# Weight units between attention steps: the two token halves alternate product by product

## The chip, the cores and the metric

One core of one Trainium2 chip runs the whole program. The metric is the device time of one execution in microseconds, as the median of several runs; one more execution was taken with the hardware profiler on. Five engines work side by side: TensorE (PE; its weight loads are listed apart as PEld), VectorE (DVE), ScalarE (ACT), GpSimd (POOL) and SyncE (SP). Each runs its own instructions strictly in the order written in the program, and they wait for each other through semaphores.

## The reference, cut to what matters

One layer of a decoder trunk is computed for a prompt of 512 tokens and a sample group of 32 tokens that share the weights. The input projection makes all queries, keys, values and gate inputs; three kinds of heads use them; then come an output projection and an MLP, each with a layer norm.

```python
z = h @ w_in                                   # 1024 -> 2816 columns
qa, ka, va, qb, kb, vb, uc, vc = jnp.split(z, splits, axis=-1)
o_a = moba_attention(...)                      # 6 heads x 64, softmax over chosen key blocks, ALiBi
o_b = stick_breaking_attention(...)            # 6 heads x 64, sigmoids and a running product
o_c = chunk_spatial_gating(uc, vc, w_s, b_s)   # gate in chunks of 128
h = layer_norm(DEEPNORM_ALPHA * h + mixed @ w_out, ln1_g, ln1_b)
f = jnp.square(jax.nn.relu(h @ w_ff1)) @ w_ff2
h = layer_norm(DEEPNORM_ALPHA * h + f, ln2_g, ln2_b)
```

The change lies in `h @ w_in`, in the part that is computed while the prompt's attention runs.

## The kernel before, in words

The 544 tokens lie along the free axis, so a product has 128 weight columns as its stationary operand and tokens as its moving one. The tokens are cut into two halves, half 0 with 256 and half 1 with 288 columns (`WIDE`). Values are kept as a high and a low part, and every product is made three times: high weights with high tokens, high weights with low tokens, low weights with high tokens (`product`, its matmul in L1639).

A weight unit is 128 columns of `w_in` with all 1024 rows: 8 row tiles x 3 passes x 2 halves = 48 products. There are 22 units in the input projection. Units 0 to 2 are computed ahead. The 19 units 3 to 21 are cut into eight groups of six products each (`in_unit(u, c)`, c from 0 to 7), and the 152 groups are spread among the attention steps: three of them in each step.

The attention of the prompt runs in six passes, one for each pair of heads: passes 1 to 3 with softmax, passes 4 to 6 stick-breaking. A pass has eight items (four query blocks x two heads; the code counts them as s = 0 to 7, and so does the text), and a pass holds 24 groups, which are three units: the query, key and value columns of the next pass. So a unit ends, and the next one begins, at three places of a pass: between the second and third group of item 2, between the first and second group of item 5, and behind the third group of item 7, where the next pass begins.

The sums of half 0 lie in bank 0 of `acc`, those of half 1 in bank 1. There is one such pair for all units, so a unit's first product into a bank has to wait until the old sums there have been read. ACT reads half 0 (`read_half`, L808 to L818), DVE reads half 1 (`read_half`, L1176 to L1186); each read waits for `half_done`, which the last product of a half raises, and raises `acc_act` or `acc_dve`, for which PE waits.

Before the change the four groups c = 0 to 3 make half 0 and the groups 4 to 7 half 1:

```python
if c == 0:
    pe.wait_ge(lo_done, u + 1)
    if u:
        pe.wait_ge(acc_act, u)
if c == 4 and u:
    pe.wait_ge(acc_dve, u)
hf = c // 4
product(w_hi, w_lo, u % RING, cols, h_hi, h_lo, range(KT), acc[:, hf, 0:WIDE[hf]], hf,
        slice(6 * (c % 4), 6 * (c % 4 + 1)))
```

The order on ACT and DVE is written out by hand. ACT reads half 0 of the three units of a pass in the items 1, 3 and 6, DVE reads half 1 in the items 2, 5 and 7. Around these reads stand, on ACT: the probabilities of each item (`probs`; line L860 for softmax, L856 and L863 for stick-breaking), the copy of the turned probabilities (L883), the high parts of q for the next pass in item 4 (`stack_q_hi`, L830, four instructions) and of k in item 6 behind the read (`stack_k_hi`, L837, two). On DVE: a row maximum and a scaling in each softmax item (L1217 to L1228), a scan and a product in each stick-breaking item (L1239, L1243), the low parts of q in item 4 (L1196, four instructions, each pair waiting for ACT's high parts) and of k in item 6 (L1203, two), and in item 2, ahead of the read, the copy of the samples' new keys and values (`kv_new`, L1267), which waits for two transposes on PE (L1766). PE's score products of the next pass (L1718 to L1724) wait for k's high and low parts. The MLP later in the program has a routine of its own (`both_halves`, L2000) and two pairs of banks that take turns.

Of the kernel before, what the change touches and what calls it, by code (L numbers as in the profile page):

```python
# [36 lines left out]
KT = D_MODEL // P  # L37
# [7 lines left out]
WIDE = (T - CUT, CUT)  # L45
# [29 lines left out]
RING = 4  # L75
# [10 lines left out]
def tile_cols(t):  # L86
    return SAMPLES if t == QT else slice(NS + P * t, NS + P * (t + 1))
# [16 lines left out]
def hybrid_layer(nc, x_prompt, x_sample, weights, cache_k_a, cache_v_a, cache_k_b, cache_v_b,  # L104
# [14 lines left out]
    with ExitStack() as ctx:  # L119
        def sb(name, shape, dt=F32, to=None):  # L120
            return (to or ctx).enter_context(nc.sbuf_tensor(name, shape, dt))

        def sem(name):
            return ctx.enter_context(nc.semaphore(name))
# [3 lines left out]
        h_hi = sb("h_hi", [P, KT, T], F32R)  # L128
        h_lo = sb("h_lo", [P, KT, T], F32R)
# [3 lines left out]
        w_hi = sb("w_hi", [P, RING, KT * P], F32R)  # L133
        w_lo = sb("w_lo", [P, RING, KT * P], F32R)
# [104 lines left out]
        acc = ctx.enter_context(nc.psum_tensor("acc", [P, 4, 512], F32))  # L239
# [13 lines left out]
        def ident(r):  # L253
            return c_("ident", r, 0, r)
# [23 lines left out]
        half_done = sem("half_done")  # L278
        acc_act, acc_dve = sem("acc_act"), sem("acc_dve")
# [155 lines left out]
        def halves(hf):  # L435

            return (slice(CUT, T), slice(0, CUT))[hf]
# [1169 lines left out]
        def _(pe):  # L1607
# [23 lines left out]
            def product(wh, wl, slot, cols, hi, lo, ks, out, hf, part=slice(None), fresh=True):  # L1631


                work = [(k, pas) for k in range(len(ks)) for pas in range(3)]
                for k, pas in work[part]:
                    w = (wh, wh, wl)[pas]
                    x = (hi, lo, hi)[pas]
                    last = k == len(ks) - 1 and pas == 2
                    mm = pe.matmul(out, w[:, slot, cols(k)], x[:, ks[k], halves(hf)],  # L1639
                                   start=(fresh and k == 0 and pas == 0), stop=last)  # L1640
                    if last:
                        mm.then_inc(half_done, 1)

            def cols(k):
                return slice(P * k, P * (k + 1))

            def in_unit(u, c):

                if c == 0:
                    pe.wait_ge(lo_done, u + 1)  # L1650
                    if u:
                        pe.wait_ge(acc_act, u)
                if c == 4 and u:
                    pe.wait_ge(acc_dve, u)
                hf = c // 4
                product(w_hi, w_lo, u % RING, cols, h_hi, h_lo, range(KT), acc[:, hf, 0:WIDE[hf]], hf,
                        slice(6 * (c % 4), 6 * (c % 4 + 1)))

            def first_unit(u, q):

# [134 lines left out]
            for n in range(ITEMS + 4):  # L1795
                i, s = divmod(n, 8)
                if n < ITEMS:
                    if s == 0:
                        pe.wait_ge(acc_act, 3 * i + 2)
                        pe.wait_ge(acc_dve, 3 * i + 2)  # L1800
                    scores(n)
                for uc in fill[3 * n:3 * n + 1]:
                    in_unit(*uc)
                if 2 <= n < ITEMS + 2:
                    turn_probs(n - 2)
                if n == ITEMS + 1:
                    s_scores(0)
                if n == ITEMS + 2:
                    s_scores(1)
                for uc in fill[3 * n + 1:3 * n + 2]:  # L1810
                    in_unit(*uc)
                if n >= 4 and n % 4 == 2:
                    values(n - 5)
                    values(n - 3)
                if n < ITEMS and s < 3:
                    turn_kv(i, s)
                for uc in fill[3 * n + 2:3 * n + 3]:
                    in_unit(*uc)
# [50 lines left out]
            for t in range(QT):  # L1869
                for ct in range(2):  # L1870
                    mm = pe.transpose(acc[:, t // 2, W_C * (t % 2) + P * ct:W_C * (t % 2) + P * (ct + 1)],
                                      z_c[:, 2 + ct, tile_cols(t)], ident(P))
            mm.then_inc(vt_ready, 1)
            for ct in range(2):
                mm = pe.transpose(s_bank[1][0:NS, P * (2 + ct):P * (3 + ct)], z_c[:, 2 + ct, SAMPLES], ident(P))
# [240 lines left out]
            for j in range(2):  # L2116
                pe.matmul(acc[:, 2 + j, :], y_rows[:, :], gb[:, 512 * j:512 * (j + 1)], start=False,
                          stop=True).then_inc(y_gained, 1)
# [110 lines left out]
```

## Time and profile before

| | |
|---|---|
| median of 3 runs | 698.24 us (698.01 to 699.11) |
| the profiled execution | 697.22 us, its span 695.4 us |
| PE busy | 682.0 us, 98% of the span, 5643 matmuls and as many weight loads |
| DVE, ACT, POOL busy | 362.9, 265.4, 341.1 us |
| the stage that the change touches | about 37 to 214 us of the span |

Busy time of an engine is the time in which it had an instruction under way. Matmuls overlap, so their durations in a timeline are longer than the distance between their starts; the cost of a product is read from the starts. A timeline row has the start in us, the duration in us, engine, line and operation, out<-in, and in square brackets the idle time before it with what ended that.

### The profile page before, as it was taken

The page shows a single profiled execution, that of the slowest core. Times are in us where ns is not written, and L with a number is a line of the kernel's source. Part 1 is how long each engine was busy: PE and PEld are TensorE (multiplying, and loading weights), DVE is VectorE, ACT ScalarE, POOL GpSimd, SP SyncE. Part 2 cuts the span into 40 slices and gives each one's busy share as a digit, 9 for nine tenths or more (in the row PEclk, how much of TensorE's full clock was granted, in tenths as well). Part 3 has the DMA queues.
Part 4 walks back from the last instruction along what each step waited for, and adds up shares of the span by engine and source line. Part 5 has one row for each costly group of instructions (what it writes and reads, how often), then busy time and mean ns, then how long its engine had stood idle before and what let it go on. Part 6 is the DMA issues. An engine that isn't in the chain of part 4 may idle for free.

```text
span 695.4 us, 13894 instructions
## 1 busy us (share of the span) xinstructions
PE 682.0 (98%) x5643; PEld 656.1 (94%) x5643; DVE 362.9 (52%) x710; ACT 265.4 (38%) x512; POOL 341.1 (49%) x438
## 2 busy tenths in 40 slices
PE   8999999999999999999999999999999999999996
PEld 5989999999997589999999999999999999999995
DVE  7745646576655546589633524525325335245246
ACT  6866666777656334552222112212112112122112
POOL 4554233444444034407964645545545556455437
PEclk9999999999999999999999999999999999999998
DMA  7362231321448922102232222222222222322303
GB/s 242 100 213 73 82 92 61 91 84 49 137 165 278 345 75 92 62 32 91 90 124 78 83 94 82 91 91 92 91 91 89 95 65 88 94 90 91 122 1 129
DMA packets 34005, 73.66 MB, mean 106 GB/s; under 512 B 3988, under 2 KB 19380, under 8 KB 33942
## 3 DMA queue, kind: packets, MB, share of 16 engines
q1 hardware_dynamic: 26822, 68.88, 30.1%
q10 hardware_dynamic: 6864, 3.90, 1.9%
q8 instruction: 45, 0.74, 0.4%
q14 instruction: 18, 0.15, 0.1%
q0 software_dynamic: 256, 0.00, 0.0%
HBM read 67.16 MB, written 5.60 MB: 105 GB/s over the span
## 4 chain that ended last, share of the span: by engine, by line
PE 89%; DVE 3%; ACT 2%; DMA 2%; SPq 2%; issue 1%; POOL 0%; ACTq 0%; DVEq 0%
PE acc L2000 48%; PE acc L1639 29%; PE o_bank L1747 2%; PE acc L1733 1%; PE t_bank L1733 1%; DMA k_t<-cache_k_b 1%; DMA xin<-x_prompt 1%; PE acc L1763 1%; ACT xin L752 1%; SPq L542 1%; PE s_bank L1723 1%; DMA w_raw<-weights 1%; PE s_bank L1722 1%; PE s_bank L1719 0%; PE s_bank L1720 0%
## 5 line engine op out<-in xcount | busy, mean ns | idle before, releaser
L629 POOL TENSOR_TENSOR w_lo<-w_raw,w_hi 128x256 fp32r<-128x256 f32 x352 | 280.2, 827 | 301.4 <-ACT w_hi L731 301.4
L731 ACT ACTIVATE w_hi<-w_raw 128x1024 fp32r<-128x1024 f32 x88 | 92.9, 1057 | 161.1 <-PE acc L2000 132.5
L1639 PE MATMUL acc<-h_hi,w_hi 128*128 128x288 f32 (+1 forms) x416 | 129.2, 311 | 1.7 <-DVE h_lo L1142 1.1
L1639 PE MATMUL acc<-h_lo,w_hi 128*128 128x288 f32 (+1 forms) x416 | 119.6, 288 | 0.0
L1639 PE MATMUL acc<-h_hi,w_lo 128*128 128x288 f32 (+1 forms) x416 | 119.5, 287 | 0.0
L1564 DVE TENSOR_TENSOR res<-res,acc 128x256 f32<-128x256 f32 x112 | 43.9, 433 | 104.2 <-PE acc L2000 104.2
L2000 PE MATMUL acc<-h_hi,w_lo 128*128 128x256 f32 x448 | 92.3, 288 | 0.0
L2000 PE MATMUL acc<-m_hi,w_lo 128*128 128x256 f32 x448 | 92.3, 288 | 0.0
L2000 PE MATMUL acc<-m_hi,w_hi 128*128 128x256 f32 x448 | 92.3, 287 | 0.0
L2000 PE MATMUL acc<-h_hi,w_hi 128*128 128x256 f32 x448 | 92.3, 287 | 0.0
L2000 PE MATMUL acc<-h_lo,w_hi 128*128 128x256 f32 x448 | 92.2, 287 | 0.0
L2000 PE MATMUL acc<-m_lo,w_hi 128*128 128x256 f32 x448 | 92.2, 287 | 0.0
L1639 PEld LDWEIGHTS acc<-h_hi,w_hi 128*128 128x128 f32 x416 | 78.4, 189 | 4.9 <-DVE h_lo L1142 2.3
L1639 PEld LDWEIGHTS acc<-h_lo,w_hi 128*128 128x128 f32 x416 | 78.6, 189 | 0.3
L1639 PEld LDWEIGHTS acc<-h_hi,w_lo 128*128 128x128 f32 x416 | 78.1, 188 | 0.0
L2000 PEld LDWEIGHTS acc<-m_lo,w_hi 128*128 128x128 f32 x448 | 72.0, 188 | 0.0
L2000 PEld LDWEIGHTS acc<-h_lo,w_hi 128*128 128x128 f32 x448 | 71.9, 188 | 0.0
L2000 PEld LDWEIGHTS acc<-m_hi,w_hi 128*128 128x128 f32 x448 | 71.7, 188 | 0.0
L2000 PEld LDWEIGHTS acc<-h_hi,w_hi 128*128 128x128 f32 x448 | 71.7, 188 | 0.0
L2000 PEld LDWEIGHTS acc<-h_hi,w_lo 128*128 128x128 f32 x448 | 71.7, 188 | 0.0
L2000 PEld LDWEIGHTS acc<-m_hi,w_lo 128*128 128x128 f32 x448 | 71.7, 188 | 0.0
L1066 ACT ACTIVATE relu<-acc 128x256 f32<-128x256 f32 x28 | 10.8, 386 | 120.4 <-PE acc L2000 120.4
(280 smaller groups left out, 1121.0 us busy)
## 6 DMA issues: line engine op xcount, KB each, us to landing
w_raw<-weights SPq DMA_DIRECT2D x94, 512.0 KB, 3.4
k_t<-cache_k_a SPq DMA_DIRECT2D x16, 192.0 KB, 4.1
k_t<-cache_k_b SPq DMA_DIRECT2D x16, 192.0 KB, 4.2
v_pg<-cache_v_a SPq DMA_DIRECT2D x8, 192.0 KB, 4.2
v_pg<-cache_v_b SPq DMA_DIRECT2D x8, 192.0 KB, 4.2
k_t<-cache_v_b SPq DMA_DIRECT2D x8, 192.0 KB, 4.4
y_prompt<-y_n SPq DMA_DIRECT2D x6, 256.0 KB, 2.1
xin<-x_prompt SPq DMA_DIRECT2D x4, 256.0 KB, 3.8
```

The costliest lines, as they stand in the source:

```text
L542: sp.dma_start(values_of(gi, b4, pg), value_pages[y][pages[PAGES * (4 * grp + b4) + pg]]).then_inc(values_sem(gi, b4)[0], 16)
L629: op = pool.tensor_tensor(w_lo[:, slot, part], w_raw[:, stage, part], w_hi[:, slot, part].bitcast(F32), ALU.subtract)
L731: act.activation(w_hi[:, slot, :], w_raw[:, stage, :], ACT.Copy).then_inc(hi_done, 1)
L752: act.activation(xin[0:r, t, cols], xin[0:r, t, cols], ACT.Identity, bias=x_sh[0:r, t:t + 1], scale=x_rs[0:r, t:t + 1]).then_inc(x_norm, 1)
L1066: act.activation(relu[:, j, halves(0)], acc[:, 2 * (j % 2), 0:WIDE[0]], ACT.Relu).then_inc(acc_act, 1)
L1564: dve.tensor_tensor(res[:, m, halves(hf)], res[:, m, halves(hf)], acc[:, 2 * (m % 2) + hf, 0:WIDE[hf]], ALU.add).then_inc(acc_dve, 1)
L1639: mm = pe.matmul(out, w[:, slot, cols(k)], x[:, ks[k], halves(hf)], start=(fresh and k == 0 and pas == 0), stop=last)
L1722: pe.matmul(out[:, 0:L], q[:, 0, :], k, start=True, stop=False)
L1723: pe.matmul(out[:, 0:L], q[:, 1, :], k, start=False, stop=False)
L1733: mm = pe.transpose(pt_bank(n)[:, P * kb:P * (kb + 1)], prob[:, n % 3, P * kb:P * (kb + 1)], ident(P))
L1747: mm = pe.matmul(o_bank[r, P * t:P * (t + 1)], v_tok[i % 2][:, kb, r], prob_t[hh][:, t * (t + 1) // 2 + kb, :], start=(kb == 0), stop=(kb ...
L2000: mm = pe.matmul(acc[:, at + hf, 0:WIDE[hf]], (w_hi, w_hi, w_lo)[pas][:, slot, cols(k)], (hi, lo, hi)[pas][:, ks[k], halves(hf)], start=(k ...
```

## The change

`in_unit` no longer calls `product`. A group is now one row tile with its three passes, and in each pass a product for half 0 is followed by the same weights' product for half 1. The waits for both reads stand before the first product of a unit, and both halves raise `half_done` with the last two products of the unit.

```diff
                 if c == 0:
                     pe.wait_ge(lo_done, u + 1)
-                    if u:
-                        pe.wait_ge(acc_act, u)
-                if c == 4 and u:
+                    pe.wait_ge(acc_act, u)
                     pe.wait_ge(acc_dve, u)
-                hf = c // 4
-                product(w_hi, w_lo, u % RING, cols, h_hi, h_lo, range(KT), acc[:, hf, 0:WIDE[hf]], hf,
-                        slice(6 * (c % 4), 6 * (c % 4 + 1)))
+                for w, x, pas in ((w_hi, h_hi, 0), (w_hi, h_lo, 1), (w_lo, h_hi, 2)):
+                    last = c == KT - 1 and pas == 2
+                    for hf in range(2):
+                        mm = pe.matmul(acc[:, hf, 0:WIDE[hf]], w[:, u % RING, cols(c)], x[:, c, halves(hf)],
+                                       start=(c == 0 and pas == 0), stop=last)
+                        if last:
+                            mm.then_inc(half_done, 1)
```

The order of the instructions changes on PE alone; ACT, DVE and SP keep theirs. On PE, in item 5 of the second pass, the end of one unit and the start of the next stood before as follows (`h_hi`, `h_lo` are the tokens, `w_hi`, `w_lo` the weights, the two L1733 are the transposes of an item's probabilities; behind "waits" are the semaphores):

```order
L1639 MATMUL acc<-h_hi,w_hi 128x288
L1639 MATMUL acc<-h_lo,w_hi 128x288
L1639 MATMUL acc<-h_hi,w_lo 128x288
L1733 MATMUL acc<-cst,prob 128x128 [waits pt_read,p_scaled]
L1733 MATMUL acc<-cst,prob 128x128
L1639 MATMUL acc<-h_hi,w_hi 128x256 [waits acc_act,lo_done]
L1639 MATMUL acc<-h_lo,w_hi 128x256
L1639 MATMUL acc<-h_hi,w_lo 128x256
```

The same place on PE now:

```order
L1656 MATMUL acc<-h_lo,w_hi 128x288
L1656 MATMUL acc<-h_hi,w_lo 128x256
L1656 MATMUL acc<-h_hi,w_lo 128x288
L1735 MATMUL acc<-cst,prob 128x128 [waits pt_read,p_scaled]
L1735 MATMUL acc<-cst,prob 128x128
L1656 MATMUL acc<-h_hi,w_hi 128x256 [waits acc_dve,acc_act,lo_done]
L1656 MATMUL acc<-h_hi,w_hi 128x288
L1656 MATMUL acc<-h_lo,w_hi 128x256
```

The wait for DVE's read has moved from a unit's fifth group to its first product, and half 0 of the old unit now ends one product before the unit's end. That fifth group, on PE in item 6 of the same pass, stood before with a wait of its own, behind the value products L1747:

```order
L1747 MATMUL o_bank<-prob_t,v_tok 64x128 x3
L1639 MATMUL acc<-h_hi,w_hi 128x288 [waits acc_dve]
L1639 MATMUL acc<-h_lo,w_hi 128x288
L1639 MATMUL acc<-h_hi,w_lo 128x288
L1639 MATMUL acc<-h_hi,w_hi 128x288
```

It now stands there without one:

```order
L1749 MATMUL o_bank<-prob_t,v_tok 64x128 x3
L1656 MATMUL acc<-h_hi,w_hi 128x256
L1656 MATMUL acc<-h_hi,w_hi 128x288
L1656 MATMUL acc<-h_lo,w_hi 128x256
L1656 MATMUL acc<-h_lo,w_hi 128x288
```

No wait is left in the middle of a unit. On ACT, unchanged, the read of half 0 in item 3 of the second pass (L818) stands ahead of the next item's probabilities and of q's high parts:

```order
L903 ACTIVATE m_hi<-o_bank 128x512 [waits o_ready]
L818 ACTIVATE z_kv<-acc 128x256 [waits k_stack_lo,half_done]
L860 ACTIVATE prob,rsum<-s_bank,nmx 128x384 [waits pt_ready,max_ready]
L883 ACTIVATE prob_t<-t_bank 128x256 [waits pt_ready]
L830 ACTIVATE q_st<-z_q 64x256 [waits s_ready,acc_dve,acc_act]
L830 ACTIVATE q_st<-z_q 64x256 x3
```

Here nothing has moved; the `half_done` for which L818 waits is raised four groups later than before.

## Rows read from the trace of the kernel before

**Rows 1.** Busy time by stretch, second pass: stretch, PE, PEld, DVE, ACT, POOL, clock, DMA, GB/s

```profile
64.00:92.00 28.00, 28.00 (x241) 27.08 (x240) 16.06 (x47) 17.31 (x45) 10.04 (x16) 1.00 0.25 76
```

**Rows 2.** Timeline of PE, second pass, at the unit boundaries

```profile
75.33 0.36 PE L1639 MATMUL acc<-h_hi,w_hi 128*128 128x256 f32 x1
...
83.17 0.38 PE L1733 MATMUL acc<-cst,prob 128*128 128x128 f32 x2
83.31 0.36 PE L1639 MATMUL acc<-h_hi,w_hi 128*128 128x256 f32 x1
...
92.74 0.34 PE L1639 MATMUL acc<-h_hi,w_hi 128*128 128x256 f32 x1
```

**Rows 3.** Timeline of ACT, second pass

```profile
80.23 0.58 ACT L860 ACTIVATE prob<-s_bank,nmx 128x384 f32<-128x384 f32 x1 [0.92 <-DVE nmx L1219]
...
87.66 0.39 ACT L818 ACTIVATE z_kv<-acc 128x256 f32<-128x256 f32 x1
87.93 1.28 ACT L837 ACTIVATE m_hi<-z_kv 64x512 fp32r<-64x512 f32 x2
```

**Rows 4.** Timeline of DVE, second pass

```profile
75.95 0.43 DVE L1184 TENSOR_SCALAR z_q<-acc 128x288 f32<-128x288 f32 x1
...
81.51 1.78 DVE L1196 TENSOR_TENSOR q_st<-z_q,q_st 64x256 fp32r<-64x256 f32 x4 [0.85 <-ACT q_st L830]
...
84.50 0.45 DVE L1186 COPY z_kv<-acc 128x288 f32<-128x288 f32 x1
...
88.58 1.77 DVE L1203 TENSOR_TENSOR m_hi<-z_kv,m_hi 64x512 fp32r<-64x512 f32 x2 [1.48 <-ACT m_hi L837]
...
92.66 0.46 DVE L1186 COPY z_kv<-acc 128x288 f32<-128x288 f32 x1 [0.92 <-PE acc L1639]
```

**Rows 5.** Chain of work, second pass; then MLP products by stretch (PE, clock, DMA, GB/s)

```profile
80.42 1.59 PE acc L1639 x12
...
83.55 1.42 PE acc L1639 x12
...
380.00:420.00 40.00, 40.00 (x322) 1.00 0.29 93
```

**Rows 6.** Timeline of ACT, fourth pass

```profile
134.74 0.39 ACT L818 ACTIVATE z_kv<-acc 128x256 f32<-128x256 f32 x1 [0.65 <-PE acc L1639]
...
136.22 0.38 ACT L883 ACTIVATE prob_t<-t_bank 128x256 f32<-128x256 f32 x1 [0.20 <-PE t_bank L1733]
```

**Rows 7.** Timeline of DVE, fourth pass

```profile
136.94 1.77 DVE L1196 TENSOR_TENSOR q_st<-z_q,q_st 64x256 fp32r<-64x256 f32 x4 [1.07 <-ACT q_st L830]
...
140.21 0.45 DVE L1186 COPY z_kv<-acc 128x288 f32<-128x288 f32 x1
...
143.95 1.77 DVE L1203 TENSOR_TENSOR m_hi<-z_kv,m_hi 64x512 fp32r<-64x512 f32 x2 [1.48 <-ACT m_hi L837]
...
148.09 0.46 DVE L1186 COPY z_kv<-acc 128x288 f32<-128x288 f32 x1 [0.40 <-PE acc L1639]
```

**Rows 8.** Timelines of ACT, PE and DVE, first pass

```profile
45.13 0.38 ACT L816 ACTIVATE z_q<-acc 128x256 f32<-128x256 f32 x1 [0.46 <-ACT v_tok L896]
...
46.08 0.36 PE L1639 MATMUL acc<-h_hi,w_hi 128*128 128x256 f32 x1
...
49.19 0.33 PE L1733 MATMUL acc<-cst,prob 128*128 128x128 f32 x1 [1.11 <-DVE prob L1228]
...
49.38 0.43 DVE L1184 TENSOR_SCALAR z_q<-acc 128x288 f32<-128x288 f32 x1
```

**Rows 9.** Timeline of PE, first and last microseconds of the span

```profile
1.61 5.52 PE L1612 MATMUL acc<-qbd 128*128 128x512 f32 x8 [1.61 <-POOL qbd L636]
...
5.18 1.95 PE L1612 MATMUL acc<-qbd 128*128 128x512 f32 x4
...
688.46 1.98 PE L2117 MATMUL acc<-gb,y_rows 2*128 2x512 f32 x4 [0.55 <-ACT y_rows L1092]
```

**Rows 10.** Busy time by stretch, near the end: columns as in rows 1

```profile
691.00:692.00 1.00, 0.00 (x0) 0.00 (x0) 0.98 (x1) 0.50 (x1) 0.43 (x1) 0.70 0.82 311
```

## Prediction

> **What bounds the kernel now.** I read the busy times by stretch first, then the timelines of TensorE (PE), ScalarE (ACT) and VectorE (DVE) over one pass of the attention stage. The reader is to see in the first that PE is busy for 28.00 of 28.00 us of the second pass, while DVE has 16.06 and ACT 17.31 us of work [rows 1]. So the stage is bound by PE, and the other engines' work lies beside it; what they wait for costs nothing as long as PE has products to run. Every us in which PE stands still here is added to the end, because what follows needs the whole stage.
>
> Then the timelines, at the three places of a pass where one weight unit ends and the next begins. I call them the first, second and third boundary: in item 2, in item 5, and at the change to the next pass. At each, PE goes from one unit to the next without a gap [rows 2], although the two reads of the finished sums are late: at the second boundary the next unit starts at 83.31, and DVE copies its half of the old unit only at 84.50 [rows 2, 4]. That is harmless now: the half that DVE reads is overwritten only after four more groups of six products, and the half that ACT reads was finished four groups earlier.
>
> **What the change does to a product.** Each group still holds six products and six weight loads, now three of 256 and three of 288 columns with the halves alternating. Before, twelve of 256 columns take 1.42 us and twelve of 288 take 1.59 us, 125 ns on the mean [rows 5]. The MLP of the same kernel already alternates the halves with the same pair of widths and needs 40.00 us for 322 products, 124 ns each [rows 5]. So the 912 products of the 19 units gain about 1 ns each at most, 0.9 us in all; I take nothing. The Trainium skill (TensorE: Matmul & The Clock Gate, Part 2, step 1 of the phases) says that weights are loaded apart from the product so that one load can serve many products, which would favour two products in a row with the same weights. The MLP's 124 ns show no such gain; by the rule the sum could turn round, and that is the last rival below.
>
> **What the change does to the waits.** Both halves now end with the last two products of a unit, and the first product of the next unit waits for both reads. Nothing hides a read any more except the attention work that stands between. And a read isn't only as long as itself: ACT and DVE run their queues in order, and the queues were laid out for a half 0 that is ready four groups earlier. ACT comes to its read, waits there until the unit's end, and only then does what stands behind it; at two of three boundaries DVE waits for just that work before it reaches its own read. Step by step; a hand-over between engines is set at 0.1 us, an estimate that can be off by 0.1 either way.
>
> First boundary, passes 2 to 6. DVE's read of q stands behind its copy of kv_new, which waits for PE's transposes at the boundary. It starts at 75.95 and takes 0.43 [rows 4], so PE's next unit, which began at 75.33 [rows 2], begins at 76.48: 1.1 us, five times, 5.7.
>
> First boundary, pass 1. ACT reads its half at 45.13, and DVE reads at 49.38 for 0.43, since q's low parts stand before it and wait for ACT's high parts [rows 8]. With the change ACT can read only when the unit ends, just before the two transposes ahead of 46.08, about 45.97; all behind it shifts by 0.84. DVE's read ends at 50.65, PE goes on at 50.75 instead of 46.08: 4.7 us. The wait of 1.11 at 49.19 for a scaled probability [rows 8] is then over before PE arrives. Net 3.6.
>
> Second boundary, softmax passes (1 to 3). The unit's last group ends at 83.17, where the transposes start [rows 2]; half 0 ends one product earlier, so ACT reads at about 83.2. Behind the read (0.27 until the next instruction [rows 3]) stand the probabilities of item 4, a copy, and q's high parts for the next pass. DVE's low parts need these and now start 81.51 - 80.23 = 1.28 us after ACT's probabilities [rows 3, 4]: 83.2 + 0.27 + 1.28 = 84.75. From them to DVE's read it is 84.50 - 81.51 = 2.99 (four low parts, a row maximum, a scaling), and the read takes 0.45 [rows 4]: 88.19. PE starts at 88.29 instead of 83.31: 5.0 us, three times, 15.0.
>
> Third boundary, softmax passes. DVE sees the unit end at 92.66 [rows 4], so ACT reads half 0 at 92.53. Behind its read stand k's high parts; DVE's low parts start 88.58 - 87.66 = 0.92 after the read [rows 3, 4]: 93.45. From there to DVE's read it is now 92.66 - 0.92 (its idle time) - 88.58 = 3.16, and the read takes 0.46: 97.07. The three score products need k too and run meanwhile. PE starts the unit at 97.17 instead of 92.74 [rows 2]: 4.4 us, three times, 13.2.
>
> Stick-breaking passes (4 and 5). Two sigmoids and a scan stand in place of the softmax. Second boundary: from ACT's read to the low parts 136.94 - 134.74 = 2.20, less the 0.20 that ACT idled, 2.00 [rows 6, 7]; to DVE's read 140.21 - 136.94 = 3.27, the read 0.45 [rows 7], the hand-over 0.1; ACT starts 0.11 before the old start as above: 5.7 us, twice, 11.4. Third boundary: 0.92, then 148.09 - 0.40 - 143.95 = 3.74, then 0.46 and 0.1 [rows 7], less the 0.21 by which ACT starts before the old start: 5.0 us, twice, 10.0.
>
> Last pass. Nothing is stacked for a next one. Second boundary: ACT's read and sigmoids 136.22 - 0.20 - 134.74 = 1.28 [rows 6], scan and product 3.27 - 1.77 = 1.50, read and hand-over 0.55 [rows 7], less 0.11: 3.2. Third: only the reads, 0.7. Unit 21: ACT's read stands behind a copy of o_bank that needs later PE work already: 0.
>
> Sum: 5.7 + 3.6 + 15.0 + 13.2 + 11.4 + 10.0 + 3.2 + 0.7 = 62.8 us. What is late next doesn't take this back: while PE stands, the other queues empty, but PE is what bounds the stage.
>
> **The clock in the waits.** No wait of PE in this stage is longer than 1.11 us now, so the trace shows no clock after waits of 4.7 to 5.7 us; I bound it from both ends of the run. Below: it holds, as in rows 1 (granted 1.00). Above: at the start, after idling, the first four matmuls of L1612 need 5.18 - 1.61 = 3.57 us and the next four 1.95 [rows 9], so coming back costs 1.6 us; at the end, PE has only four small matmuls from 688.46 on [rows 9], and the granted clock falls within 691 to 692, from 1.00 towards 0.50 (from 2.4 to 1.2 GHz) [rows 10]. Those some 3 us are shorter than my six unbroken waits (pass 1's first boundary and five second ones), so I take a fall in these six: 6 x 1.6 = 9.6. At the third boundary the scores break the wait in two; I take none there and keep five more for the upper end. The same page of the Trainium skill (HAM oscillation) says that gaps between matmul groups let the clock drop again and again, each time with the way back to pay; nothing in this stage of the trace shows it yet.
>
> **How it goes.** The profiled execution took 697.22 us, 1.0 below the median of 698.24, so I add to the median.
> - Forecast: 698.2 + 62.8 + 9.6 = 770.6. Chance 0.50.
> - The clock holds: 698.2 + 62.8 = 761. For it: all waits so far are followed by full clock. Against it: rows 9 and 10. Chance 0.22.
> - The clock falls at the third boundaries too: 5 more falls, 8 us, 778.6, and up to 788 if a return takes longer than at the start. Chance 0.20.
> - Only the reads themselves are exposed: 18 boundaries at 0.46 + 0.1, 10 us, 708. This needs the stacking of q and k to be done before the unit ends. Against it: in the program it stands behind ACT's read. Chance 0.05.
> - Not slower: the second product of each pair gets cheap because its weights already lie in the array. To pay for 62.8 us each of the 912 products must fall by 69 ns, from 125 to 56; from there on the kernel is not slower, 698 or less. Against it: the MLP's 124 ns in the same form. Chance 0.03.
>
> The range takes in the first three, with the chains short by an eighth at its lower end (62.8 down to 55, the clock held): 753 to 788. A difference of 0.2% is about what a measurement of this kernel can tell from none; slower 0.97, the rest split evenly.
>
> **What would show it.** In the changed kernel PE's first product of a unit waits for DVE's read 18 times, some 1 us at the first boundaries and some 5 at the others; DVE's low parts of q and k start after the unit's end, not before; products keep 125 ns. Waits of under 1 us at the second and third boundaries would show the queues wrong; a granted clock of 1.00 throughout would show the 9.6 us wrong.

## The result, and the profile after

| | before | after |
|---|---|---|
| median | 698.37 us (698.01 to 699.11, 4 runs) | 784.17 us (783.89 to 784.41, 4 runs) |
| span of the profiled execution | 695.4 us | 782.1 us |
| PE busy | 682.0 us, 98% | 713.2 us, 91% |
| mean granted clock | 0.997 | 0.952 |

The change makes the kernel slower by 85.8 us: the ratio is 1.1227, with a 95% interval of 1.1207 to 1.1246. The forecast was 770.6, the range 753 to 788. The time lies nearest to the rival in which the clock falls at the third boundaries too (778.6, up to 788).

The page of the kernel after: its first line, PE's share, and the granted clock in 40 slices.

```profile
span 782.1 us, 13894 instructions
...
PE 713.2 (91%) x5643; PEld 681.5 (87%) x5643; DVE 360.0 (46%) x710; ACT 264.3 (34%) x512; POOL 337.7 (43%) x438
...
PEclk9989889889897999999999999999999999999999
```

The work is the same, 5643 matmuls and as many weight loads. Yet PE's busy time is 31.2 us longer and its idle time rises from 13.4 to 68.9 us. So there are two losses: PE stands still, and when it runs, part of the time it runs slower. The dents in the clock lie in the slices of the attention stage.

The waits of PE in that stage (engine, tile and line <- what ended the wait: total us, times, longest):

```profile
PE acc L1656 <- DVE z_kv L1186: 31.0, 10, 5.3
PE acc L1656 <- DVE z_q L1184: 7.9, 5, 4.0
PE s_bank L1724 <- ACT prob L863: 5.3, 2, 2.7
PE s_bank L1720 <- DVE m_hi L1203: 2.6, 1, 2.6
```

The first two rows are a unit's first product that waits for DVE's read. The others are score products at third boundaries, which wait for k's low parts; two more rows like the last one are left out. For L1724 the profile names ACT's probabilities (L863) twice: there they end 0.3 us behind k's low parts, and like these they stand behind ACT's read. Together with the last pass (L1176: 0.96, 2.93 and 0.64) these are 56.5 us. Before, the one wait of the stage over 1 us was the 1.11 in [rows 8].

The timeline of PE around the boundaries (start us, duration us, engine, line, operation, out<-in, in brackets the idle time before it and what ended it) answers to [rows 2]:

```profile
50.76 0.79 PE L1656 MATMUL acc<-h_hi,w_hi 128*128 128x256 f32 x2 [4.04 <-DVE z_q L1184]
...
95.12 0.49 PE L1656 MATMUL acc<-h_hi,w_hi 128*128 128x256 f32 x2 [0.96 <-DVE z_q L1184]
...
102.17 0.41 PE L1656 MATMUL acc<-h_hi,w_hi 128*128 128x256 f32 x2
102.42 0.41 PE L1656 MATMUL acc<-h_lo,w_hi 128*128 128x256 f32 x2
102.67 0.41 PE L1656 MATMUL acc<-h_hi,w_lo 128*128 128x256 f32 x2
102.92 0.38 PE L1735 MATMUL acc<-cst,prob 128*128 128x128 f32 x2
108.12 0.79 PE L1656 MATMUL acc<-h_hi,w_hi 128*128 128x256 f32 x2 [4.82 <-DVE z_kv L1186]
108.71 0.66 PE L1656 MATMUL acc<-h_lo,w_hi 128*128 128x256 f32 x2
109.16 0.66 PE L1656 MATMUL acc<-h_hi,w_lo 128*128 128x256 f32 x2
...
119.47 0.41 PE L1656 MATMUL acc<-h_hi,w_lo 128*128 128x256 f32 x2
122.49 0.30 PE L1720 MATMUL s_bank<-dist_r,sid_r 128*128 128x128 f32 x1 [2.60 <-DVE m_hi L1203]
...
124.02 0.80 PE L1656 MATMUL acc<-h_hi,w_hi 128*128 128x256 f32 x2 [1.01 <-DVE z_kv L1186]
...
193.49 0.79 PE L1656 MATMUL acc<-h_hi,w_hi 128*128 128x256 f32 x2 [5.29 <-DVE z_kv L1186]
...
209.73 0.79 PE L1656 MATMUL acc<-h_hi,w_hi 128*128 128x256 f32 x2 [1.61 <-DVE z_kv L1186]
```

Read from top to bottom: the first boundary of pass 1 and of pass 2, the second boundary of pass 2 with the three pairs ahead of it, the third boundary of pass 2, and the second and third of pass 4. A pair of products is one row "x2". Ahead of the wait, pairs start 0.25 us apart (102.17, 102.42, 102.67); behind it, 0.45 (108.71, 109.16). The second loss sits right behind the first.

Busy time by stretch (stretch, PE, PEld, DVE, ACT, POOL, granted clock, DMA, GB/s) shows why. It answers to [rows 1], where the clock was 1.00 and PE busy without a gap:

```profile
102.00:106.80 4.80, 1.30 (x10) 1.06 (x9) 2.15 (x5) 2.75 (x8) 0.00 (x0) 1.00 0.00 0
106.80:113.50 6.70, 5.38 (x21) 5.12 (x22) 2.04 (x9) 1.99 (x5) 2.80 (x4) 0.50 0.12 13
...
123.90:127.20 3.30, 3.18 (x14) 3.21 (x15) 0.88 (x4) 1.50 (x4) 2.07 (x4) 0.50 0.01 2
```

The second row is the second boundary of pass 2: the clock falls to 0.50 (1.2 GHz) while PE waits, and stays there well into the next unit's products. The third row is the third boundary of that pass. There are 12 such stretches in the stage, at pass 1's first boundary, all six second boundaries and all five third ones. In them PE is busy for 52.7 us.

### The profile page after: what moved, and what is told of

It is laid out like the page before. It is cut to its first block, busy times and chain, and to the rows that moved or that the text cites. A ratio compares the mean times of both kernels' runs of the same rounds, so it can differ in the third digit from the quotient of the medians.

```text
span 782.1 us, 13894 instructions
## 1 busy us (share of the span) xinstructions
PE 713.2 (91%) x5643; PEld 681.5 (87%) x5643; DVE 360.0 (46%) x710; ACT 264.3 (34%) x512; POOL 337.7 (43%) x438
## 4 chain that ended last, share of the span: by engine, by line
PE 84%; DVE 7%; issue 2%; ACT 2%; SPq 1%; DMA 1%; POOL 1%; ACTq 0%; DVEq 0%; POOLq 0%
PE acc L2002 43%; PE acc L1656 18%; PE acc L1639 12%; PE o_bank L1749 2%; DVE q_st L1196 1%; PE t_bank L1735 1%; PE acc L1612 1%; PE acc L1765 1%; DVE left L1239 1%; PE acc L1735 1%; DMA k_t<-cache_k_b 1%; POOL wo_lo L692 1%; DMA w_raw<-weights 1%; SPq L542 1%; DVE m_lo L1203 1%
## 5 line engine op out<-in xcount | busy, mean ns | idle before, releaser
L1656 PE MATMUL acc<-h_hi,w_hi 128*128 128x256 f32 (+1 forms) x304 | 79.5, 347 | 43.6 <-DVE z_kv L1186 31.0
L1656 PEld LDWEIGHTS acc<-h_hi,w_hi 128*128 128x128 f32 x304 | 54.2, 217 | 49.5 <-issue 48.3
L2002 PEld LDWEIGHTS acc<-h_lo,w_hi 128*128 128x128 f32 x448 | 71.9, 188 | 0.0
L2002 PEld LDWEIGHTS acc<-h_hi,w_lo 128*128 128x128 f32 x448 | 71.8, 188 | 0.0
L2002 PEld LDWEIGHTS acc<-h_hi,w_hi 128*128 128x128 f32 x448 | 71.7, 188 | 0.0
L1656 PE MATMUL acc<-h_lo,w_hi 128*128 128x256 f32 (+1 forms) x304 | 69.3, 313 | 0.0
L1656 PE MATMUL acc<-h_hi,w_lo 128*128 128x256 f32 (+1 forms) x304 | 68.6, 310 | 0.0
L1656 PEld LDWEIGHTS acc<-h_lo,w_hi 128*128 128x128 f32 x304 | 56.0, 216 | 0.0
L1656 PEld LDWEIGHTS acc<-h_hi,w_lo 128*128 128x128 f32 x304 | 55.2, 212 | 0.0
```

The source lines that it names most:

```text
L1656: mm = pe.matmul(acc[:, hf, 0:WIDE[hf]], w[:, u % RING, cols(c)], x[:, c, halves(hf)], start=(c == 0 and pas == 0), stop=last)
L2002: mm = pe.matmul(acc[:, at + hf, 0:WIDE[hf]], (w_hi, w_hi, w_lo)[pas][:, slot, cols(k)], (hi, lo, hi)[pas][:, ks[k], halves(hf)], start=(k ...
```

## Where the 85.8 us went

**Waits.** The idle time in brackets begins only when the last product has run out, so I take the distance of starts, after minus before. Second boundary of pass 2: 108.12 - 102.92 = 5.20 against 0.14 in [rows 2]: 5.1 us. Third boundary of pass 2: 124.02 - 119.47 = 4.55 from the last pair to the next unit, against 0.55 before (92.19 to 92.74): 4.0. The others by the same rule:

| boundary | worked | measured | times |
|---|---|---|---|
| first, pass 1 (net of the wait that goes) | 3.6 | 3.2 | 1 |
| first, passes 2 to 6 | 1.1 | 1.2 | 5 |
| second, softmax | 5.0 | 5.1 | 3 |
| third, softmax | 4.4 | 3.8 to 4.0 | 3 |
| second, stick-breaking | 5.7 | 5.5 | 2 |
| third, stick-breaking (idle 4.2 + 0.4) | 5.0 | 4.6 | 2 |
| last pass, both | 3.9 | 3.9 | 1 |

The sum is 3.2 + 6.0 + 15.3 + 11.8 + 11.0 + 9.2 + 3.9 = 60.4 us, against 62.8 worked.

**Clock.** At half clock a pair takes 0.45 instead of 0.25, so 0.20 / 0.45 = 44% of PE's busy time in those stretches is lost: 52.7 x 0.44 = 23.4 us, or 1.95 for each of 12 falls. Together 60.4 + 23.4 = 83.8.

PE's own starts allow a check of this sum: the first product of the stage and the last value products at its end, first in the kernel before, then in the kernel after, and a stretch of the kernel after that lies behind the stage.

```profile
38.20 0.36 PE L1639 MATMUL acc<-h_hi,w_hi 128*128 128x256 f32 x1 [0.28 <-ACT z_kv L818]
...
213.87 1.75 PE L1747 MATMUL o_bank<-prob_t,v_tok 128*64 128x128 f32 x28
```

```profile
38.59 0.49 PE L1656 MATMUL acc<-h_hi,w_hi 128*128 128x256 f32 x2 [0.23 <-issue]
...
298.99 1.75 PE L1749 MATMUL o_bank<-prob_t,v_tok 128*64 128x128 f32 x28
```

```profile
321.80:325.20 3.40, 3.40 (x52) 1.37 (x44) 1.36 (x4) 1.66 (x3) 0.00 (x0) 0.50 1.04 370
```

The stage takes 175.67 us before and 260.40 after, 84.7 more; 0.9 of them stay unassigned. The last row is a thirteenth fall of the clock, behind the stage. It follows a wait of 1.84 us for a transfer (of `k_t`, for which PE waited 0.84 before), and the same work takes about 1.5 us longer in it than before. With it and 0.4 us that were lost ahead of the stage, the account comes to 86.6 of the 86.7 us by which the two profiled executions differ. (The medians differ by 85.8. The wait for the transfer itself is 1.0 us longer, but ahead of it the kernel before loses 1.0 us on other transfers.)

## The experiments

Three questions: what makes the waits long, what the falls of the clock cost, and whether the alternation of the products costs anything by itself. The theory was that a product's price is unchanged, that the waits come from both halves ending at once together with the reads' places in the queues, and that the clock adds about 2 us per fall. Rivals: the wait for both reads at a unit's start is enough for the loss; or the alternating products are dearer. The kernel before, measured beside them, took 699.25 us for four of the experiments, and 700.27 us for two: every read where its unit ends, and dummy products at the second boundaries alone.

### Both waits first, old order of the products

```diff
 # the kernel before
                 if c == 0:
                     pe.wait_ge(lo_done, u + 1)
-                    if u:
-                        pe.wait_ge(acc_act, u)
-                if c == 4 and u:
+                    pe.wait_ge(acc_act, u)
                     pe.wait_ge(acc_dve, u)
```

> The kernel before with its products in the old order (half 0 in groups 0 to 3, half 1 in groups 4 to 7), but with both waits in front of a unit's first product. Queue theory: ACT's reads come early as before, so nothing is held up; PE waits only for DVE's read of half 1 where it stands: 1.1 us at a first boundary (some 2.7 net in pass 1), 1.7 at a second (0.6 in the last pass), 0.5 at a third; sum 20 us, about 719 us, clock 1.00. Rival, the moved wait alone is the cost: 770 us or more.

Measured: 722.93 us, ratio 1.0343 (1.0305 to 1.0381), 23.7 us more than before. Waits of PE in the stage:

```profile
PE acc L1639 <- DVE z_kv L1186: 9.5, 10, 1.6
PE acc L1639 <- DVE z_q L1184: 7.6, 5, 3.8
PE acc L1639 <- DVE z_c L1176: 2.0, 3, 1.0
```

The wait for DVE at the first product is there 18 times, as after, and costs less than a third of what the change costs. Half 0 is ready early here, ACT reads it early, and so q's and k's high and low parts are done by the time the unit ends; DVE's read is then late by at most 1.6 us (3.8 in pass 1). So the added wait alone isn't enough. The 3.9 us above the expected 719 go with two falls of the clock, which had not been expected: one ahead of the stage and one behind the 3.8 in pass 1. The waits of 1.6 were followed by none.

### Half 0 late, old products and old waits on PE

```diff
 # the kernel before, read_half on ACT
-                act.wait_ge(half_done, 2 * u + 1 if u >= 3 else (3, 4, 6)[u])
+                act.wait_ge(half_done, 2 * u + 2 if u >= 3 else (3, 4, 6)[u])
```

> The kernel before with its products and PE's waits as they were, but ACT's read of half 0 waits for the end of the whole unit (the semaphore of half 1). Queue theory: ACT holds q's and k's parts as in the changed kernel, but DVE's read isn't waited for until a unit's fifth group; PE waits 0.4 us for ACT's read and 1 to 2 us for scaled probabilities behind the second boundary, some 3 us for k's low parts at the third: 28 us, about 726 us, up to 734 with falls of the clock. Rival, the late half 0 alone makes the loss: 770 us or more.

Measured: 733.46 us, ratio 1.0495 (1.0457 to 1.0533), 34.2 us more. ACT now reads only when the whole unit is done, as after the change, but PE still needs DVE's read only four groups later, as before. The waits of PE in the stage, then the timeline of PE and the clock at the third boundary of pass 2:

```profile
PE t_bank L1733 <- DVE prob L1243: 3.7, 3, 1.7
PE t_bank L1733 <- DVE prob L1228: 3.3, 3, 1.1
PE s_bank L1718 <- DVE m_lo L1203: 2.7, 1, 2.7
...
PE acc L1639 <- ACT z_kv L818: 2.0, 6, 0.3
```

```profile
103.00 0.34 PE L1718 MATMUL s_bank<-dist_r,sid_r 128*128 128x128 f32 x1 [2.73 <-DVE m_hi L1203]
```

```profile
103.20:106.40 3.20, 3.20 (x16) 3.20 (x16) 2.02 (x9) 2.45 (x6) 0.76 (x2) 0.50 0.01 3
```

The waits have another place: the score products wait 2.7 us at all five third boundaries (for k's low parts; at two of them the profile again names ACT's L863), and the turned probabilities come late. The unbroken wait of 2.73 shown here was followed by a granted clock of 0.50, which happened at four of those five boundaries; the time, at the upper end of what was expected, goes with these falls. Neither part of the change gives the 85.8, and the two alone add to 23.7 + 34.2 = 57.9. Together they make a chain that neither has alone: PE needs DVE's read, DVE's read stands behind the low parts, these behind ACT's high parts, and these behind ACT's read of a half that has only just ended.

### The same products, ACT's reads behind the work that DVE needs

```diff
 # the kernel after, ACT
-                    if s in (1, 3, 6):
-                        read_half(3 * (i + 1) + (1, 3, 6).index(s))
                     if n == 1:
                         stack_q_hi(i, 1)
                     if s in (2, 5, 7):
                         u = 3 * (i + 1) + (2, 5, 7).index(s)
+                        read_half(u)
                         hi_unit(u + RING)
```

> The changed kernel, but ACT reads half 0 in items 2, 5 and 7, behind the work that it held up, instead of items 1, 3 and 6. Queue theory: q's and k's parts are no longer held behind the read; at the second boundary PE waits only for the two reads where they now stand (about 2 us), at the third for one DVE copy (0.5 us), at the first as before (1.1 us); sum some 22 us over the kernel before, about 720 us, and no fall of the clock in the stage, since no wait is over 3 us. Rival, the bank pair itself (any order of reads leaves PE without a free bank): stays near the changed kernel, over 770 us.

Measured: 727.61 us, ratio 1.0395 (1.0355 to 1.0435): of the 85.8 us, 57.4 are gone, though PE's program is that of the kernel after. The timeline of all engines at the second boundary of pass 2:

```profile
95.11 0.45 DVE L1185 COPY z_kv<-acc 128x288 f32<-128x288 f32 x1
...
95.53 0.39 ACT L818 ACTIVATE z_kv<-acc 128x256 f32<-128x256 f32 x1
...
96.02 0.49 PE L1655 MATMUL acc<-h_hi,w_hi 128*128 128x256 f32 x2 [2.05 <-ACT z_kv L818]
```

DVE reads before ACT now, and PE is released by ACT: 2.05 us of wait where it was 4.82. The order of the two queues, not the products, made the wait long. The 7 us above the expected 720 go with four falls of the clock (in us of the span: 15.9 to 22.7, ahead of the stage and so not of this edit's making, 50.0 to 56.8, 128.5 to 131.9, 265.0 to 268.5). I had allowed for none, since no wait was to be over 3 us. That reason doesn't hold: the second fall goes with a wait of 3.58 at pass 1's first boundary, but the third follows a wait of 2.04 at pass 3's second boundary, while waits of 2.03 and 2.05 at those of passes 1 and 2 were followed by none; the fourth lies behind the stage, after a wait of 1.59 for a transfer.

### Every read where its unit ends, on both engines

Here ACT reads first thing in the items 2 and 5, and in item 7 behind its copies; DVE reads in item 2 ahead of `kv_new`, in item 5 first, and in item 7 last.

```diff
 # the kernel after, ACT
+                if n < ITEMS and s in (2, 5):
+                    read_half(3 * (i + 1) + (2, 5).index(s))
                 if n < ITEMS:
                     probs(n)
...
-                    if s in (1, 3, 6):
-                        read_half(3 * (i + 1) + (1, 3, 6).index(s))
...
+                    if s == 7:
+                        read_half(3 * (i + 1) + 2)
```

> The changed kernel with both reads put where the unit ends: ACT reads first thing in items 2 and 5 and behind the copies in item 7; DVE reads in item 2 ahead of the kv_new copy, in item 5 first thing, in item 7 last. Queue theory: nothing is held up and nothing stands ahead of a read, so what is left is one read and two hand-overs per boundary: 0 at the first (the value products cover it; 2.3 in pass 1), 0.6 at the second, 0.5 at the third, 0.8 in the last pass; 9 us, about 708 us, up to 712 with falls of the clock. Rival, alternating the halves costs something in the products themselves: at least 715 us, with more than 125 ns per product at full clock.

Measured: 710.95 us, ratio 1.0172 (1.0138 to 1.0206), 10.7 us more than before on the same chip. Waits of PE in the stage, and the second boundary of pass 2:

```profile
PE acc L1661 <- DVE z_kv L1188: 4.3, 10, 0.5
PE acc L1661 <- DVE z_q L1186: 3.4, 1, 3.4
PE acc L1661 <- DVE z_c L1178: 1.1, 2, 0.6
```

```profile
89.73 0.49 PE L1661 MATMUL acc<-h_hi,w_hi 128*128 128x256 f32 x2 [0.55 <-DVE z_kv L1188]
```

This is the rival "only the reads are exposed" (708), made to happen by moving the reads. What is left is one read's length at most boundaries and the 3.4 in pass 1. With 8.8 us of waits and two falls of the clock (one ahead of the stage, one behind it) nothing is left over for dearer products. No version beat the kernel before: with one pair of banks and halves that end together, 13 of the 18 units still showed their read here; only at the first boundaries of passes 2 to 6 did the value products cover it.

### Dummy products in the waits

This keeps PE busy and leaves the work that it waits for where it was. It adds 298 products whose sums no one reads; all the kernel's own work stays.

```diff
 # the kernel after, PE
+            def keep_busy(count):
+                for _ in range(count):
+                    pe.matmul(acc[:, 3, 0:256], id_r[:, :], dist_r[:, 0:256], start=True, stop=True)
...
                     if s == 0:
+                        if i:
+                            keep_busy(20)
...
+                if n < ITEMS and s == 5:
+                    keep_busy(36 if i + 1 < 2 * PAIRS else 18)
                 for uc in fill[3 * n + 1:3 * n + 2]:
```

> The changed kernel with extra products into an idle bank in front of the waits at the second (36 products of 256 columns, 18 in the last pass) and third boundaries (20), 298 in all, each batch shorter than the wait that it fills. Clock theory: PE stays at 2.4 GHz, and what the changed kernel takes over the 62.8 us of worked waits goes: 762 us (758 to 767), granted clock back to 0.99 or more with a fall left only at pass 1's first boundary. Rival, the waits themselves are longer than worked out: stays over 775 us, with the clock at 0.99.

Measured: 764.25 us, ratio 1.0919 (1.0882 to 1.0956), 19.9 us less than the kernel after although it does more. The timeline of PE at the second boundary of pass 2 and the clock there:

```profile
99.41 4.55 PE L1798 MATMUL acc<-dist_r,id_r 128*128 128x256 f32 x36
104.47 0.49 PE L1656 MATMUL acc<-h_hi,w_hi 128*128 128x256 f32 x2 [0.52 <-DVE z_kv L1186]
```

```profile
103.50:108.00 4.50, 3.98 (x30) 3.68 (x30) 1.78 (x7) 2.02 (x5) 2.56 (x4) 1.00 0.00 0
```

The next unit starts just as late, 5.06 us behind the first dummy, but with the clock at 1.00. The distance to before, 65.0 us, is the waits plus four falls that remain, where one had been expected: one at the first boundary of pass 1, where there are no dummies, two at the third boundaries of passes 4 and 5, each behind a wait of 1.61 that comes after dummies and score products, and one ahead of the stage. So the waits are confirmed at about their worked size: 65.0 less 4 x 1.9 is 57, and 60.4 were read from the rows.

### Dummy products at the second boundaries alone

The same kernel without `keep_busy(20)`.

> The changed kernel with extra products in front of the waits at the second boundaries only (36 each, 18 in the last pass). The waits at the third boundaries are left empty. If the broken waits of 2.6 and 1 us let the clock fall by themselves, the falls at the five third boundaries and at pass 1's first stay, some 2 us each: about 773 us, clock 0.97. Rival, the clock falls at the third boundaries only because it had fallen at the second ones before: 764 us as with both filled, clock 0.99.

Measured: 770.88 us, ratio 1.1022 (1.0981 to 1.1064). The third boundary of pass 2 and the clock there:

```profile
118.20 0.45 PE L1720 MATMUL s_bank<-dist_r,sid_r 128*128 128x128 f32 x1 [2.60 <-DVE m_hi L1203]
...
119.73 0.79 PE L1656 MATMUL acc<-h_hi,w_hi 128*128 128x256 f32 x2 [0.66 <-DVE z_kv L1186]
```

```profile
118.20:121.60 3.40, 2.75 (x11) 2.59 (x12) 2.22 (x9) 2.45 (x6) 0.76 (x2) 0.50 0.01 2
```

The clock falls at all five third boundaries, though it stayed up at the second ones; so the rival is out. Against the kernel after, 784.17 - 770.88 = 13.3 us go with seven falls fewer in the profiled executions, the six at second boundaries and the one behind the stage: 1.9 each. Against the kernel with all dummies, 770.88 - 764.25 = 6.6 us go with three falls more, since there only two third boundaries have one; that kernel also loses 0.9 us in a fall ahead of the stage, which this one has not, so the three cost 7.5, or 2.5 each. Measured as distances from the kernel before beside each (85.8, 70.6 and 65.0) the steps are 15.2 and 5.6 us, and a fall costs 2.2 either way. This settles the term that the forecast had left out: the clock does fall at third boundaries, with the three score products in between, and it is paid with about 2 us.

## Why the prediction was right, and what was mis-sized

**The bound.** Right. With PE busy without a gap in the stage, each wait went straight to the end, and the queues that emptied meanwhile gave nothing back.

**The price of a product.** Right: pairs of 256 and 288 columns start 0.25 us apart at full clock, 125 ns each, as in [rows 5]. The rival in which the second product of a pair gets cheap falls with the same rows, and with 5643 weight loads for 5643 matmuls. The Trainium skill (TensorE: Matmul & The Clock Gate, Part 2, step 1) says that weights are loaded apart from the product so that one load can serve many products. In this program each product has a load of its own, so no run here shows what one load for two products would give.

**The waits.** Right, and for the reason given. The chain of a second boundary shows it step by step; first the timeline of ACT, then that of DVE, kernel after, pass 2. They answer to [rows 3, 4].

```profile
102.98 0.38 ACT L818 ACTIVATE z_kv<-acc 128x256 f32<-128x256 f32 x1 [4.61 <-PE acc L1656]
103.27 0.57 ACT L860 ACTIVATE prob<-s_bank,nmx 128x384 f32<-128x384 f32 x1
...
104.09 1.73 ACT L830 ACTIVATE q_st<-z_q 64x256 fp32r<-64x256 f32 x4
```

```profile
104.53 1.77 DVE L1196 TENSOR_TENSOR q_st<-z_q,q_st 64x256 fp32r<-64x256 f32 x4 [3.94 <-ACT q_st L830]
...
107.52 0.45 DVE L1186 COPY z_kv<-acc 128x288 f32<-128x288 f32 x1
...
120.72 1.41 DVE L1203 TENSOR_TENSOR m_hi<-z_kv,m_hi 64x512 fp32r<-64x512 f32 x2 [6.82 <-ACT m_hi L837]
...
123.42 0.45 DVE L1186 COPY z_kv<-acc 128x288 f32<-128x288 f32 x1
```

ACT idles 4.61 us in front of its read, because it stands first in the queue; DVE idles 3.94 for ACT's high parts. From the transposes at the unit's end (102.92) the low parts start after 1.61, DVE's read after 4.60, PE after 5.20; worked were 1.58, 4.57 and 5.12 from 83.17. At the third boundary the worked 4.4 was 0.4 to 0.6 too long: the low parts of k took 1.41 instead of 1.77 in [rows 4]. That is over half of the 2.4 us by which the sum of the waits was too high.

**The clock.** The step that failed. I worked 6 falls x 1.6 = 9.6 us; there are 12 in the stage, and they cost 23.4 by the rows, 1.95 each; the two kernels with dummies give 1.9 to 2.5. Two things were wrong:
- "At the third boundary the scores break the wait in two; I take none there." Three score products, 0.5 us of work between a wait of 2.60 and one of 0.78 to 1.61, didn't hold the clock: it fell at all five. The last pass's second boundary (2.93) fell as well and wasn't in my six either. That is 6 falls x 1.95 = 11.7 us, most of the miss.
- The 1.6 us of a return came from the start of the run, where four matmuls of 512 columns took 3.57 instead of 1.95 [rows 9]. In the stage a fall costs 1.95, since PE ran for 52.7 / 12 = 4.4 us a fall at half clock, against 3.57 at the start: another 6 x 0.35 = 2.1 us.

Both went the same way and were partly set off by the waits: 9.6 + 11.7 + 2.1 = 23.4 for the clock, less 2.4 for the waits. From the forecast of 770.6 that makes 782.0; most of the rest is the fall behind the stage, of which the forecast knew nothing. The range held because it had been drawn wide enough for falls at the third boundaries, not because the forecast's own sum was right. The rival with falls at the third boundaries had the right mechanism (778.6, and 788 as its end). It deserved more than its 0.20: [rows 9] and [rows 10] show a fall in which PE still had a few short products, and that is what a third boundary looks like.

## What to carry to other kernels

When an order of work makes two results ready at the same time that used to be ready one after the other, look at every queue in which one of them stands ahead of other work: the price is not the read but everything that is held up behind it, here 5 us for reads of 0.45. When a saturated TensorE gets new waits of some us, count a fall of the clock for each of them (in the kernel after it fell at 12 of 12 waits of 2.6 us and more), also where a few small products break the wait, and price it from half-clock busy time (here about 2 us each). And where two causes only bite together, test each alone: 23.7 and 34.2 us did not add to 85.8.

## What the runs showed of the hardware that I had not expected

- In the kernel after, waits of 2.6 to 2.9 us were followed by a granted clock of 0.50, even with three short products between them and the next wait (122.49 to 124.02), and so was one of 2.73 without a second wait in the kernel with half 0 late. The Trainium skill (TensorE: Matmul & The Clock Gate, "A second HAM failure mode: psum-queue depth-cycling") tells of a kernel that cycles through banks and in which frequent short idles between groups of products make the clock go down and up. The trace agrees as far as the clock goes, which went down and up 12 times in this stage; but here PE waited for one pair of banks and cycled through none.
- Useless products paid: 298 of them, some 37 us of PE time at 125 ns, lay in waits that were there anyway and brought the kernel from 784.17 to 764.25 us.
- The same wait does not always bring the clock down. In the kernel with half 0 late, the wait of 2.7 us was followed by a fall at four of five third boundaries. With every read where its unit ends, the wait of 3.38 at pass 1's first boundary was followed by none: the granted clock behind it was 1.00, and pairs started 0.25 us apart at once (52.06, 52.31). With ACT's reads behind other work, one of three waits of 2.0 was followed by a fall. What decides between them stays open.
